# Own products follow the key tiles by three instead of two, own rows are scaled whole, and two input tiles are split in halves

**Profile.** The page is one execution under the profiler, slowest core; times in us unless marked ns, Lnnn a source line. Parts: engine busy times, 40 slices in busy tenths (PEclk is TensorE's granted clock), DMA queues, the critical chain, the costliest instruction groups (busy, mean ns, idle before and its releaser), DMA issues.

```text
span 338.4 us, 4930 instructions; the slowest of 8 cores (336.9 to 338.4 us)
## 1 busy us (share of the span) xinstructions
PE 329.8 (97%) x1902; PEld 287.0 (85%) x1902; DVE 263.0 (78%) x332; ACT 233.4 (69%) x335; POOL 9.7 (3%) x11
## 2 busy tenths in 40 slices
PE   8999989999999999999999999999999999999993
PEld 8999979997888888899998888877788888888883
DVE  1656998887879963997988576887988997897754
ACT  2688877787278835557876395757689977797713
POOL 0000000000000016300000000000000000000000
PEclk9999999999999999999999999999999999999999
DMA  7999994339530002548799959939999999999401
GB/s 173 306 334 338 318 306 146 124 126 276 222 125 0 3 19 107 180 161 308 257 319 322 341 207 287 334 145 264 332 340 351 345 341 353 344 349 340 183 1 62
DMA packets 13383, 79.43 MB, mean 235 GB/s; under 512 B 1616, under 2 KB 2096, under 8 KB 5296
## 3 DMA queue, kind: packets, MB, share of 16 engines
q1 hardware_dynamic: 13072, 78.90, 69.8%
q10 hardware_dynamic: 288, 0.22, 0.2%
HBM read 78.59 MB, written 0.52 MB: 234 GB/s over the span
## 4 chain that ended last, share of the span: by engine, by line
PE 92%; DVE 4%; DMA 2%; issue 1%; ACT 1%; DVEq 0%
PE ps L1526 27%; PE ps L1528 26%; PE ps L1527 26%; PE ps L1709 3%; PE ps L1741 2%; DMA own_x<-xt_in 2%; DVE w_parts L1071 1%; PE ps L1560 1%; PE ps L1546 1%; PE ps L1599 1%; DVE own_x_lo L1100 1%; PE ps L1749 1%; PE ps L1563 1%; PE ps L1771 1%; DVE a_hi L1092 0%
## 5 line engine op out<-in xcount | busy, mean ns | idle before, releaser
L648 ACT ACTIVATE w_parts<-w_raw 128x2048 fp32r<-128x2048 f32 x40 | 75.6, 1908 | 0.1
L1071 DVE TENSOR_TENSOR w_parts<-w_raw,w_parts 128x2048 fp32r<-128x2048 f32 x24 | 54.7, 2287 | 6.3 <-ACT w_parts L648 6.2
L1526 PE MATMUL ps<-w_parts,a_hi 128*128 128x512 f32 (+1 forms) x132 | 51.4, 389 | 0.2
L1527 PE MATMUL ps<-w_parts,a_hi 128*128 128x512 f32 x120 | 46.8, 390 | 0.0
L648 ACT ACTIVATE w_hi<-w_raw 128x2048 fp32r<-128x2048 f32 x22 | 41.6, 1912 | 1.6 <-DMA w_raw<-w_in 1.6
L1527 PE MATMUL ps<-w_raw_lo,a_hi 128*128 128x512 f32 (+1 forms) x100 | 38.1, 381 | 0.0
L1526 PE MATMUL ps<-w_hi,a_hi 128*128 128x512 f32 x88 | 35.0, 398 | 0.2
L1071 DVE TENSOR_TENSOR w_raw_lo<-w_raw,w_parts 128x2048 fp32r<-128x2048 f32 x15 | 33.8, 2283 | 1.4 <-ACT w_parts L648 1.4
L1526 PE MATMUL ps<-w_parts,xt_hi 128*128 128x272 f32 x112 | 33.4, 299 | 0.5 <-issue 0.5
L1528 PE MATMUL ps<-w_parts,xt_raw_lo 128*128 128x272 f32 x112 | 31.9, 285 | 0.0
L1527 PE MATMUL ps<-w_parts,xt_hi 128*128 128x272 f32 x112 | 31.8, 284 | 0.0
(11 more groups left out here) (242 smaller groups left out, 735.8 us busy)
## 6 DMA issues: line engine op xcount, KB each, us to landing
w_raw<-w_in SPq DMA_DIRECT2D x62, 1024.0 KB, 11.4
xt_raw<-xt_in SPq DMA_DIRECT2D x7, 512.0 KB, 7.7
xr_raw<-xr_in SPq DMA_DIRECT2D x7, 512.0 KB, 11.2
w_raw<-wk_in SPq DMA_DIRECT2D x4, 528.0 KB, 10.3
own_x<-xt_in SPq DMA_DIRECT2D x2, 512.0 KB, 7.7
mem_raw<-mem_in SPq DMA_DIRECT2D x1, 1024.0 KB, 5.7
h<-x_in SPq DMA_DIRECT2D x1, 512.0 KB, 13.5
gfin<-gfin_in SPq DMA_DIRECT2D x1, 512.0 KB, 22.7
```

The source lines that it names most:

```text
L648: return A.activation(dst, src, ACT.Copy, scale=scale)
L1071: V.tensor_tensor(lo_of(u), raw_of(u), hi_of(u).bitcast(F32), ALU.subtract).then_inc(w_lo_ready, 1)
L1526: T.matmul(dst, a_hi, b_hi, start=start, stop=False)
L1527: T.matmul(dst, a_hi, b_lo, start=False, stop=False)
```

**Old kernel.**

| | value |
|---|---|
| time, median of 2 | 340.44 us |
| time of the profiled execution | 340.24 us |
| its span, slowest core (core 1) | 338.4 us |
| spans of the 8 cores | 336.9 to 338.4 us |
| granted TensorE clock | 0.995 to 0.999 |
| TensorE busy | 329.8 us, 97% |
| VectorE busy | 263.0 us, 78% |
| ScalarE busy | 233.4 us, 69% |
| chain that ended last | PE 92%, DVE 4%, DMA 2%, issue 1%, ACT 1% |

**Computes.**

```python
def parallel_mixer(xn, w_in, ...):            # xn = rmsnorm(x, norm_mix_g)
    proj = xn @ w_in
    gq, gk, gv, glr, gg, rq, rk, rv, rg = jnp.split(proj, idx, axis=-1)
    o_gla = gla_group(gq, gk, gv, glr, gla_w_gate, gla_b_gate)
    o_gla = rmsnorm(o_gla, gla_norm_g) * jax.nn.silu(gg)
    o_ret = retention_group(rq, rk, rv, cos, sin)
    o_ret = group_norm(o_ret, ret_norm_g) * jax.nn.silu(rg)
    return jnp.concatenate([o_gla, o_ret], axis=-1) @ w_out
# in gla_group: log_a = log_sigmoid(g_lr @ w_gate + b_gate) / 16, cumulated over the tokens
# the layer: h += mixer(...); h += cross_attention(...); h += squared_relu_mlp(...); final rmsnorm
```

**Patch.** The own products start one key tile later (units 2, 3 and 4 behind tiles 5, 6 and 7), and units 5, 6 and 7 are computed in the turned keys' stage, where only 6 and 7 were. The splits of the units move back by one tile on ScalarE and VectorE, except that both last ones of VectorE stand together behind `log_gate(7)`, and ScalarE's of unit 7 stands ahead of `gate_ln(7)`. The own rows are multiplied by the gains in one VectorE operation, and split by one operation of each engine, instead of 16 VectorE operations. Tiles 2 and 3 are split in halves, as tile 1 was; TensorE waits for the first half only ahead of the first four blocks. The gate columns of tile 0 are transposed one block earlier. One part of the tables and the rows of tile 3 are loaded later, tile 3 earlier.

```diff
-U_LAG = 2
+U_LAG = 3
@@ loads (SyncE)
-            load_xt(2)
-            load_rows(1)
+            for n in range(2, XT_SLOTS + 1):
+                load_xt(n)
+                load_rows(n - 1)
+            sp.dma_start(rope_t[:, :, :, :], rope_in).then_inc(rope_loaded, 16)
+            sp.wait_ge(k_done, 1)
+            sp.dma_start(own_x[:, :], xt_in[0, :, :]).then_inc(own_reloaded, 16)
             sp.dma_start(tables[:, 0:C_DM - C_TABLES], consts_in[:, C_TABLES:C_DM]).then_inc(tables_loaded, 16)
+            load_rows(XT_SLOTS)
...
@@ ScalarE
+            def scaled_hi():
+                act.wait_ge(own_scaled, 1)
+                copy(a0_hi[:, :], own_x[:, :]).then_inc(scaled_hi_ready, 1)
...
                 glr_of(n)
-                if n == 0:
-                    xt_hi_of(2)
+                halves_hi_of(n + 2)
                 row_norm(n + 1)
-                if n == 1:
-                    xt_hi_of(3)
             gate_ln(1)
             glr_of(2)
+            scaled_hi()
+            key_decay(1)
             xt_hi_of(4)
-            key_decay(1)
             row_norm(3)
             gate_ln(2)
-            split_to(3)
             for n in range(3, TILES):
...
-                if n == TILES - 1:
-                    project(1, gate[:, 0:512])
...
-                split_to(min(n + 1, U_VG))
+                split_to(n)
             k2_hi_of(TILES - 2)
+            project(1, gate[:, 0:512])
             xf_hi_of(2)
+            split_to(U_VG)
             gate_ln(TILES - 1)
@@ VectorE
+            def halves_lo_of(n):
+                for i in range(2):
+                    dve.wait_ge(*((xt_hi_ready, n + 1) if i else (tile_half_hi, n + 1)))
+                    raw, hi, lo = (x[:, HALVES[i]] for x in xt_slot(n))
+                    V.tensor_tensor(lo, raw, hi.bitcast(F32), ALU.subtract).then_inc(xt_lo_ready if i else tile_half_lo, 1)
+
+            def scale_own():
+                dve.wait_ge(own_reloaded, 16)
+                dve.wait_ge(k_done, 1)
+                blocks = own_x[:, :].rearrange("p (k t) -> p k t", k=KT)
+                V.tensor_tensor(blocks, blocks, gains[:, G_MIX:G_MIX + KT].unsqueeze(2).broadcast_to([P, KT, P]), ALU.mult)\
+                    .then_inc(own_scaled, 1)
...
             glr_t_of(2)
             xt_lo_of(4)
-            scaled_hi()
+            scaled_lo()
             log_gate(2)
             gate_sum(2)
-            scaled_lo()
-            lo_to(3)
+            dve.wait_ge(tables_loaded, 16)
+            V.tensor_copy(later[:, :], mixer_table(C_SUF, P))
             for n in range(4, TILES):
...
-                lo_to(n)
+                lo_to(n - 1)
@@ TensorE
-            parts = {1: (4, 6, 7), 2: (0, 4, 6), 3: (0, 4, 6), 4: (0, 4, 6)}
+            parts = {1: (4, 5, 7), 2: (0, 4, 6), 3: (0, 4, 6), 4: (0, 4, 6), 5: (0, 4, 6)}
...
             turned_keys(0, range(0, 2))
-            own_products(U_VG - 2)
+            own_products(U_VG - 3)
             turn_glr(TILES - 1)
             turned_keys(0, range(2, 4))
             gates(TILES - 1)
             turned_keys(0, range(4, PRE - 2))
             turned_keys(1, range(0, 3))
             exponents(TILES - 1)
+            own_products(U_VG - 2)
             turned_keys(1, range(3, PRE - 2))
             own_products(U_VG - 1)
```

More of the change, by code:

```diff
@@ L309, in build @@
         tables_loaded = sem("tables_loaded")
+        rope_loaded = sem("rope_loaded")
         h_loaded = sem("h_loaded")
@@ L323, in build @@
         own_reloaded = sem("own_reloaded")
+        own_scaled = sem("own_scaled")
         scaled_hi_ready = sem("scaled_hi_ready")
         scaled_lo_ready = sem("scaled_lo_ready")
[L326 to L329, removed]
+        tile_half_hi = sem("tile_half_hi")
+        tile_half_lo = sem("tile_half_lo")
         xt_hi_ready = sem("xt_hi_ready")
@@ L586, in _ @@
             sp.dma_start(wg_raw[0:GATE_ROWS, :], wg_in).then_inc(wg_loaded, 16)
-            load_xt(2)
-            load_rows(1)
-            sp.dma_start(tables[:, 0:C_DM - C_TABLES], consts_in[:, C_TABLES:C_DM]).then_inc(tables_loaded, 16)
[L590 to L594, removed]
+            for n in range(2, XT_SLOTS + 1):
[4 more added lines that the diff above has]
+            sp.dma_start(own_x[:, :], xt_in[0, :, :]).then_inc(own_reloaded, 16)
+            sp.dma_start(tables[:, 0:C_DM - C_TABLES], consts_in[:, C_TABLES:C_DM]).then_inc(tables_loaded, 16)
+            load_rows(XT_SLOTS)
             for n in range(XT_SLOTS + 1, TILES):
[L597 to L600, removed]
                 load_xt(n)
@@ L606, in _ @@
                     load_unit(U_Q + n - XT_SLOTS - 1)
-            sp.wait_ge(tables_loaded, 32)
+            sp.wait_ge(tables_loaded, 16)
             sp.dma_start(tables[:, C_DM - C_TABLES:NCONST - C_TABLES], consts_in[:, C_DM:NCONST]).then_inc(tables_loaded, 16)
@@ L674, in own_hi_of, with halves_hi_of @@
                 act.wait_ge(own_loaded, 16)
[L675 to L681, removed]
+                copy(a0_hi[:, HALVES[i]], own_x[:, HALVES[i]]).then_inc(xt_hi_ready if i else tile_half_hi, 1)
+            def halves_hi_of(n):
+                act.wait_ge(xt_loaded[n - 1], 16)
+                raw, hi, _ = xt_slot(n)
+                copy(hi[:, HALVES[0]], raw[:, HALVES[0]]).then_inc(tile_half_hi, 1)
                 copy(hi[:, HALVES[1]], raw[:, HALVES[1]]).then_inc(xt_hi_ready, 1)
+            def scaled_hi():
+                act.wait_ge(own_scaled, 1)
+                copy(a0_hi[:, :], own_x[:, :]).then_inc(scaled_hi_ready, 1)
             def xt_hi_of(n):
@@ L741, in _ @@
                 if hi == KEYS_AHEAD:
-                    first_hi()
+                    halves_hi_of(1)
             act.wait_ge(h_loaded, 16)
@@ L1073, in own_lo_of @@
             def own_lo_of(i):
-                dve.wait_ge(xt_hi_ready if i else own_half_hi, 1)
+                dve.wait_ge(xt_hi_ready if i else tile_half_hi, 1)
                 c = HALVES[i]
                 V.tensor_tensor(a0_lo[:, c], own_x[:, c], a0_hi[:, c].bitcast(F32), ALU.subtract)\
[L1078 to L1086, removed]
+                    .then_inc(xt_lo_ready if i else tile_half_lo, 1)
+            def halves_lo_of(n):
[4 more added lines that the diff above has]
+            def scale_own():
                 dve.wait_ge(own_reloaded, 16)
                 dve.wait_ge(k_done, 1)
[L1090 to L1093, removed]
+                blocks = own_x[:, :].rearrange("p (k t) -> p k t", k=KT)
+                V.tensor_tensor(blocks, blocks, gains[:, G_MIX:G_MIX + KT].unsqueeze(2).broadcast_to([P, KT, P]), ALU.mult)\
+                    .then_inc(own_scaled, 1)
             def scaled_lo():
                 dve.wait_ge(scaled_hi_ready, 1)
[L1098 to L1102, removed]
+                V.tensor_tensor(a0_lo[:, :], own_x[:, :], a0_hi[:, :].bitcast(F32), ALU.subtract).then_inc(scaled_lo_ready, 1)
             def xt_lo_of(n):
@@ L1194, in _ @@
                 if kt == HALF_KT - 1:
-                    first_lo_of(0)
-                    first_lo_of(1)
+                    halves_lo_of(1)
             gate_weights()
@@ L1201, in _ @@
                     glr_t_of(n - 1)
-                    xt_lo_of(n + 1)
+                    halves_lo_of(n + 1)
+                if n == 2:
+                    scale_own()
                 if n >= 1:
-                    if n == 2:
-                        dve.wait_ge(tables_loaded, 32)
-                        V.tensor_copy(later[:, :], mixer_table(C_SUF, P))
                     log_gate(n - 1)
@@ L1210, in _ @@
                 if n == 2:
+                    dve.wait_ge(rope_loaded, 16)
                     decayed_keys(1)
@@ L1300, in _ @@
             dve.wait_ge(gla_q_ready, 1)
-            dve.wait_ge(tables_loaded, 48)
+            dve.wait_ge(tables_loaded, 32)
             chain.done(V.copy_predicated(at_of(0), masked(C_CUM), two_banks(SCORE_BANK)))
@@ L1586, in exponents @@
                 if n == 1:
-                    pe.wait_ge(tables_loaded, 32)
+                    pe.wait_ge(tables_loaded, 16)
                 pe.wait_ge(la_ready, n + 1)
@@ L1619, in tile_ready, with half_ready, banks_free @@
                 pe.wait_ge(xt_lo_ready, n + 1)
+            def half_ready(n):
+                pe.wait_ge(tile_half_hi, n + 1)
+                pe.wait_ge(tile_half_lo, n + 1)
+            def banks_free(n):
                 if n >= 3:
@@ L1624, in tile_ready @@
                     pe.wait_ge(glr_ready, n - 1)
-            pe.wait_ge(own_half_hi, 1)
-            pe.wait_ge(own_half_lo, 1)
+            half_ready(0)
             products_of_ones(ONES_BEHIND_OWN)
             keys(0, LOWER)
-            pe.wait_ge(first_half_hi, 1)
-            pe.wait_ge(first_half_lo, 1)
+            half_ready(1)
             keys(1, LOWER)
@@ L1638, in _ @@
             keys(0, UPPER).then_inc(k_done, 1)
-            parts = {1: (4, 6, 7), 2: (0, 4, 6), 3: (0, 4, 6), 4: (0, 4, 6)}
```

(7 more changed lines are left out.)

**Outcome.** Change in run time: +1.6%.

| | before | after |
|---|---|---|
| median time | 340.38 us (340.0 to 341.43, 10 runs) | 346.35 us (344.18 to 347.82, 11 runs) |
| ratio | | 1.0158, 95% interval 1.0133 to 1.0183 |
| profiled execution | 340.24 us | 345.49 us |
| fastest core of a run | 336.6 to 337.6 us | 339.5 to 340.2 us |
| slowest core of a run | 338.2 to 339.7 us | 342.4 to 346.0 us |

The ratio goes with the means (345.9 and 340.5 us); the medians alone would give 1.0175. So the loss is 5.4 us by the ratio and 6.0 by the medians. The forecast was 341.6 us with a range up to 342.8.

What follows compares the result with a forecast made beforehand. TensorE, busy nearly throughout, was taken as the limit to the end. 340.4 - 1.0 (net early gain) + 2.7 (late idle TensorE) = 342.1 us, set to 341.6 because engines may run somewhat ahead; range 338.9 to 342.8.

Steps and rivals of the forecast that it cites:

- The early gains: Tiles 2 and 3, tile 3's gate product: waits of 0.19, 0.30 and 0.88 us go; with refill about 1.8 us.
- The new wait near tile 5: Two blocks into tile 5, exponents wait for VectorE's logarithm, behind decayed keys and a tile's split: 0.8 us.
- The late wait: Turned keys' stage: unit 6's split comes late, so its own product starts at 89.6 instead of 86.9: 2.7 us idle.
- The two terms put at nothing: Whole kernel: only TensorE's waits were said to change the time; granted clock and loads got no time.
- The way out that the prediction named: Turned keys' stage: both moved splits hide behind the turned keys, early savings stay: 338.9 us; no separate chance given.

**Why the prediction was wrong.**

**The main cause.** The change made the kernel 6.0 us slower by the medians (340.38 to 346.35 us). Own products had covered TensorE's waits for the lists of the other two engines. Moving them, with the lists as the change orders them, opened a wait ahead of tile 5 and two in the turned keys' stage, and on these waits the granted clock of some cores then fell. With only these two places reordered, and the distance of three and everything else of the change kept, the kernel took 338.3 us, ratio 0.9926 (0.9901 to 0.9951).

**The step that failed.** The prediction added up waits alone, and took them to be the same on all eight cores. It put the granted clock and the loads at nothing, without a reason, and it had the new wait at tile 5 at less than half its size. The next paragraphs take its terms one by one.

**The early gains: right in sum, one reason not borne out.** The prediction gave 1.8 us to three changes: the halves, the whole scaling and a weight split moved back. With the distance of the own products undone, and with it the move of the split, the kernel took 338.75 us against 340.6, 1.85 us less. So the gain came without the split's move. How it divides among the halves, the scaling, the earlier transposition and the loads was not measured.

**The new wait near tile 5: right in kind, wrong in place and size.** The prediction put 0.8 us on the exponents inside tile 5 and came to a net gain of 1.0 us early on. No wait came there. TensorE in fact stopped at the start of tile 5, because VectorE splits that tile only behind the decayed keys of tile 2, and the own product that had stood between tiles 4 and 5 was gone. The wait was 1.78 us on every core, about as large as all the early gains. VectorE had been idle for 2.76 us shortly before. With its list turned there alone, the fastest core of a run gained about 1.7 us.

**The late wait: right, and the half microsecond taken off it was not there.** The prediction followed ScalarE's list (the projection, a block of rows, the split of unit 7, then the logarithm) and VectorE's (both splits behind the logarithm) and came to 2.7 us, from which it took 0.5 because the engines might run ahead. A core that neither the clock nor the load disturbed lost 2.8 us in that stage (17.9 us, against 12.4 and a product of 2.7). With the logarithm put ahead of the split and two blocks of turned keys ahead of the product with unit 6, the fastest core of a run gained 2.8 us and the time fell to 341.66 us.

**The two terms put at nothing.**
- The clock. Behind a wait the granted clock of some cores fell to 0.50 for about 3 us; matmuls of 512 columns then followed each other by 0.43 us instead of 0.23, and the core lost 1.6 us (13.35 us from the last exponents to the own gates, against 11.76 on a core with full clock). With small products that feed nothing set into the waits no core lost its clock, the fastest cores kept their time (339.3 to 340.0 us against 339.5 to 340.2), and the median was 344.34 instead of 346.35 us: 2.0 us by the medians, 1.5 by the ratios.
- The load of unit 7. It may start only when the product with unit 4 is done, which was moved back by a tile. On four of eight cores of the profile it came 0.43 to 1.00 us after ScalarE wanted it, at the head of the chain that was already late. In the kernel with the waits filled, TensorE was idle ahead of the last exponents for 1.33 us on a core whose ScalarE had waited 0.84 us for it, and for 0.36 on one that had not waited.

**The count.** On the fastest core about as much was gained early (1.85) as tile 5's wait took (1.78), so the 2.8 us of the late stage are left, and 336.6 to 337.6 us went to 339.5 to 340.2. The prediction had 1.2 for this. The remaining 3.2 us of the 6.0 are the wider spread of the eight cores: 1.5 to 2.0 by the clock, shown by filling the waits; the rest, 1.2 to 1.7 us, is put down to the load. That was read from the traces and not isolated in a run of its own. A longer wait may also make a fall of the clock more likely: of the four cores that lost it with the early place alone reordered, three had waited 0.73 to 1.08 us for this load. How the two divide between them stays open.

**What does not add up.** The early place reordered alone gave 344.75 us, 1.6 less than the change, but 3.4 less when the late place was right already (341.66 to 338.3). Of these 3.4 us the wait is 1.8. The rest is about what one fall of the clock took from the core that it struck, 1.6. A fall may strike at either place, and the time is that of the slowest of eight cores. With one place left, the lowest mean clock of a core was 0.994 or less in each of 13 executions, so that some core seems to be struck every time.

**The way out that the prediction named.** It was that the engines reach the late stage early enough for their splits to hide, for 338.9 us. They did not in the change as made; the kernel comes to about that figure (338.3 us) once the lists are reordered.

**What to carry to other kernels.**

When a block of matmuls is moved, look not only at what now waits where it went, but at every wait that it covered where it stood: what does the next block need, and what stands ahead of that in the lists of the other engines? An engine idle just before it is late may have its list in the wrong order: here VectorE was idle for 2.76 us and then made TensorE wait 1.78. In a program timed by the slowest of eight cores, an idle stretch of TensorE may cost more than its length. In this kernel one of 1.78 us cost 3.4 where the other place was right, and about 1.6 of it is what the clock takes from the core that it strikes. Loads whose buffer is now freed later are to be looked at as well.

**What was not expected of the hardware.**

One wait of 1.78 us between otherwise busy stretches was enough for the clock to fall on some cores and not on others: with only the late lists reordered, on core 4 it read 0.81 in 44 to 47 us and 0.62 in 47 to 50, and on core 1 of the same execution 1.00 in both. Both cores had the same wait of 1.78 us. The fall began 0.8 us after the wait had ended, when TensorE was busy again. The page "TensorE: Matmul & The Clock Gate" of the Trainium skill, section "What's actually happening", says that the number of slow matmuls at a kernel's start varies from run to run. Here the place and the core of a fall in mid-kernel vary as well. What decides which cores are struck was not settled. One operation of VectorE with the gains broadcast over the columns took 1.22 us for 128x1024; the eight of 128 columns that multiplied by the gains before took 1.65 us together.
